# First projections one step behind the scale's chunks, and five weight tiles loaded after the last token tile

## What was changed

Waves of tile 0 are issued from chunk 8 on, ahead of each chunk, up to the row of two chunks before; all of them stand ahead of the square sums of tile 1. The five weight tiles for later move behind the load of tile 3, with a wait for its second quarter, and the other two buffers of the shift's ring are started one tile later.

```diff
     for m in range(KC):
+        if m >= 8:
+            waves(0, m - 1)          # issue wave(0, k) for all k < m - 1 not issued yet
         chunk(m)
...
         if m == 12:
             x_load(1, extra=[None if dry else P.ops[-1]])
-        if m in (14, 15):
-            n_stat(1, 2 * m - 28)
-            n_stat(1, 2 * m - 27)
-        if m in (13, 14):
-            n_sq(1, 2 * m - 26)
-            n_sq(1, 2 * m - 25)
-        if m >= 10:
-            for _ in range(3):
-                if done < m:
-                    wave(0, done)
-                    done += 1
+    waves(0, KC)
+    for q in range(4):
+        n_sq(1, q)
+        n_stat(1, q)
     n_rstd(1)
     x_load(2)
-    RH.start(0, 2)
-    dma("pool", qh[1](), src1(("A", I_Q + 1)), "qh1")
-    R1.start(3)
-    while done < KC:
-        wave(0, done)
-        done += 1
...
         if t == 1:
             x_load(3)
+            gate = [P.last_dma.get("xa1")]
+            dma("pool", qh[1](), src1(("A", I_Q + 1)), "qh1", extra=gate)
+            R1.start(3)
+            RH.start(0, 2)
...
-        if t == 1:
+        if t == 2:
             RH.start(2)
```

More of the change, by code:

```diff
@@ L832, in wave_out, with waves @@
         ev_k(0)(t)(b[1])
-    done = 0
+    nw = 0
+    def waves(t, upto):
+        nonlocal nw
+        while nw < upto:
+            wave(t, nw)
+            nw += 1
     for m in range(KC):
+        if m >= 8:
+            waves(0, m - 1)
         chunk(m)
```

## The computation

```python
cond = silu(c)
mod = cond @ w_mod + b_mod                      # six vectors of 2048: shift, scale, gate (mixer, MLP)
h = rmsnorm(x, g_pre_mix) * (1 + sc_a) + sh_a   # x: 2048 tokens x 2048 per core
proj = h @ w_in                                 # q, k, v and forget gate of 8 FoX heads; q, k, v of 8 SWA heads
mix = concat(fox(...), swa(...)) @ w_out
x = x + gt_a * rmsnorm(mix, g_post_mix)
h = rmsnorm(x, g_pre_mlp) * (1 + sc_m) + sh_m
x = x + gt_m * rmsnorm(relu(h @ w_up)**2 @ w_down, g_post_mlp)
```

## Baseline

| | |
|---|---|
| time, median of 3 (lowest to highest) | 3099.83 us (3097.11 to 3100.65) |
| span of the profiled execution, slowest core | 3098.5 us |
| spans of the eight cores | 3086.4 to 3098.5 us |
| PE busy over the span | 2898.8 us (94%) |

### Profiler output for the unedited kernel

One profiled execution on the slowest core, in us unless ns is written; L12 is line 12 of the kernel. 1 busy time (PEld: TensorE's weight loads), 2 busy tenths in 40 slices (PEclk: granted clock), 3 DMA queues, 4 the chain that ended last, 5 costly groups with the idle time before them and its releaser, 6 DMA issues.

```text
span 3098.5 us, 38921 instructions; the slowest of 8 cores (3086.4 to 3098.5 us)
## 1 busy us (share of the span) xinstructions
PE 2898.8 (94%) x15016; PEld 1371.8 (44%) x15016; DVE 929.4 (30%) x1489; ACT 750.9 (24%) x1224; POOL 469.1 (15%) x614
## 2 busy tenths in 40 slices
PE   2799999999998899999999999999999999999993
PEld 1336543565444444444444444444444444444441
DVE  1323455345555357641111000000233211000005
ACT  1312344554555345431111000000111111000000
POOL 1000100000001256520000111111000000111114
PEclk9899999999999999999999999999999999999997
DMA  9755655444548223454444455555788544444455
GB/s 185 214 88 112 103 92 92 72 72 72 92 72 143 69 109 123 143 116 75 76 76 80 87 90 97 99 97 94 167 189 185 92 77 75 76 77 79 75 102 197
DMA packets 99782, 327.92 MB, mean 106 GB/s; under 512 B 12144, under 2 KB 12272, under 8 KB 93200
## 3 DMA queue, kind: packets, MB, share of 16 engines
q0 software_dynamic: 58896, 213.97, 42.1%
q1 hardware_dynamic: 40704, 111.46, 10.6%
HBM read 497.32 MB, written 42.01 MB: 174 GB/s over the span
## 4 chain that ended last, share of the span: by engine, by line
PE 84%; DVE 5%; DMA 4%; ACT 3%; issue 3%; POOL 1%; SPq 0%; DVEq 0%; POOLq 0%; ACTq 0%
PE bank L387 84%; POOL acc L407 1%; DVE bank L407 1%; DMA xstA<-xP 1%; DMA xstB<-xP 1%; DMA rmod<-wMA 1%; ACT Pb L404 1%; DVE mixF L412 1%; DVE bank L412 1%; ACT rr L404 1%; DMA rsh<-wMB 0%; ACT sq L404 0%; ACT acc L404 0%; DVE sq L412 0%; DVE Y L407 0%
## 5 line engine op out<-in xcount | busy, mean ns | idle before, releaser
L387 PE MATMUL bank<-mix,rung 128*128 128x512 bf16 x4096 | 884.9, 379 | 0.0
L387 PE MATMUL bank<-a,rung 128*128 128x512 bf16 x4096 | 884.4, 379 | 0.0
L387 PEld LDWEIGHTS bank<-mix,rung 128*128 128x128 bf16 x4096 | 400.8, 98 | 484.3 <-issue 1.7
L387 PEld LDWEIGHTS bank<-a,rung 128*128 128x128 bf16 x4096 | 400.8, 98 | 483.3
L387 PE MATMUL bank<-hT,ring 128*128 128x512 bf16 x1536 | 404.0, 388 | 3.0 <-DVE sq L412 1.5
L418 DVE TENSOR_SCALAR bank<-bank 128x512 f32<-128x512 f32 x256 | 166.1, 695 | 637.6 <-PE bank L387 637.6
L404 ACT ACTIVATE a<-bank 128x512 bf16<-128x512 f32 x256 | 153.1, 598 | 693.1 <-DVE bank L418 693.1
L421 DVE COPY mixF<-bank 128x512 f32<-128x512 f32 x64 | 41.2, 686 | 842.8 <-PE bank L387 842.8
L404 ACT ACTIVATE Pb<-bank,Ctok 128x512 bf16<-128x512 f32 (+1 forms) x320 | 194.3, 626 | 292.1 <-DVE bank L407 289.6
L407 POOL TENSOR_TENSOR acc<-acc,sq 128x512 f32<-128x512 f32 x180 | 225.3, 1266 | 220.7 <-ACT sq L404 216.1
L387 PE MATMUL bank<-mix,WO 128*128 128x512 bf16 x1024 | 235.8, 384 | 13.8 <-ACT sq L404 12.5
(11 more groups left out here) (129 smaller groups left out, 1614.1 us busy)
## 6 DMA issues: line engine op xcount, KB each, us to landing
rung<-wU POOLq DMA_DIRECT2D x128, 512.0 KB, 5.3
rung<-wD POOLq DMA_DIRECT2D x128, 512.0 KB, 5.3
ring<-wMB POOLq DMA_DIRECT2D x64, 512.0 KB, 6.1
ring<-wA POOLq DMA_DIRECT2D x38, 512.0 KB, 6.3
Y<-xP SPq DMA_DIRECT2D x16, 1024.0 KB, 4.9
x1s<-Y SPq DMA_DIRECT2D x16, 1024.0 KB, 3.9
outP<-mixF SPq DMA_DIRECT2D x64, 256.0 KB, 3.0
rmod<-wMA POOLq DMA_DIRECT2D x16, 512.0 KB, 26.4
```

Of the source, the lines that this page charges most:

```text
L387: ins = e.matmul(o, lhsT=l, rhs=rh, start=st, stop=sp)
```

## Forecast, written ahead of the run

The prediction took transfers to bound the kernel up to about 120 us and PE everything behind. Tile 1 starting 14 us sooner, less 2 us for the clock, gives 3099.8 - 12 = 3088 us, range 3081 to 3095.

## Measured

Run time stayed within half a per cent, down by 0.36%.

The kernel became a little faster: 3086.75 to 3087.87 us, against 3095.14 to 3100.91 us before (median 3098.74 of 8). The ratio is 0.9964, with a 95% interval of 0.9951 to 0.9978, so 0.0036 x 3098.7 = 11 us less (7 to 15). Executions in which the cores of a die ran slower, at a lower granted clock, are left out of these times; cores 4 to 7 did so in the profiled execution of the changed kernel, so rows are read from core 3 and means are taken over cores 0 to 3, of all kernels alike.

What follows compares the result with a forecast made beforehand.

Steps and rivals of the forecast that it cites:

- The kernel is bound by its transfers up to about 120 us: Start of the kernel: DMA engines full up to about 120 us, PE busy half of the time or less.
- A weight tile costs 3.1 us of all engines: Load of tile 1: each 0.5 MB weight tile beside it takes 3.1 us of all engines, five take 15.4 us.
- The seven waves ahead of chunk 8: Tile 0: PE waits for their weights until about 65 us, so tile 1's load comes some 4 us later, about 86.
- Tile 1 is there at about 100 us: Start of tile 1: landed at about 100 us, some 6 us of norm work, first wave near 106 instead of 120.
- 2 us go back for the lower clock: Start of tile 1: 2 of the 14 us gained are given back for a lower clock after PE's idle stretch.
- The five tiles find room at 130 to 150 us: Later weights: they fit where a third of the DMA is used; everything behind is PE-bound and shifts whole, 12 us.
- The slower case of the prediction: Waves' weights land only at 68, PE runs them and tile 1's first rows at low clock: about 3104 us, chance 0.04.

## Afterwards

### Why the prediction was right

The main cause of the 11 us: the load of tile 1 no longer shares the DMA engines with five weight tiles that are needed much later. The chain's wait for it fell from 28.30 to 14.58 us on the same core, and this sets when everything behind starts. With the weights moved alone and the old order of work on PE, the kernel took 0.9962 (0.9946 to 0.9978) of the time before, no less of a gain than with the whole change (0.9964). With the whole change and only the wait of these weights taken away, it took 1.0009 (0.9997 to 1.0022).

The steps of the prediction, one by one (a tile's root is the `rstd` that ends its statistic; single times are of core 3):

- **The kernel is bound by its transfers up to about 120 us, PE being busy half of the time or less.** Right, though the rows before show PE busy up to 0.6 of the time.
- **A weight tile costs 3.1 us of all engines, five of them 15.4 us.** Right. Two of the five left early put the last quarter of tile 1 back by 6.4 us, 3.2 us each; all five account for 14.4 us between the kernels before and after, 2.9 us each.
- **The seven waves ahead of chunk 8 delay the load of tile 1 by some 4 us, to about 86.** Wrong: the load was issued at 80.23 us, against 81.15 before. The prediction took it that PE waits for the weights of the waves until about 65 us. The first seven waves need only the first of the two value tiles, and ran on from 61.40 us, when that one had landed. The kernel before stood still until the weights of chunk 10 landed at 68.1 us, so that PE, with seven waves already done by 71.5 us, had caught up with it at chunk 12.
- **Tile 1 is there at about 100 us and its first wave starts near 106 instead of 120.** Right to 2 or 3 us: the last square sum started at 97.64 and the first wave at 103.92 us, where it had started at 119.04. Of the 6 us by which the load was issued earlier than forecast, only these 2 to 3 were left, as it took 17 us to land and not 14.
- **2 us go back for the lower clock.** Right in kind, a little small. The first wave of tile 1 came 15.1 us earlier (119.04 to 103.92), but the root of tile 2 only 12.1 us earlier (144.04 to 131.99), so 3 us went back. All of them lie in the first three waves, which took 7.0 instead of 3.9 us: their matmuls took up to 0.63 instead of 0.38 us, and 0.5 us is a wait for a copy by VectorE. The two misses, start and loss, had opposite signs and by luck cancelled: -15 + 3 in place of -14 + 2.
- **The five tiles find room at 130 to 150 us, and everything behind is bound by PE and shifts whole.** Right in the main: the gain was 12.4 us at the root of tile 2, 11.6 at the first transpose of the forget gate, and 11 (7 to 15) at the end. The five tiles went sooner than forecast, from 116.2 us on, and the DMA share of 140 to 160 us was down to 0.18. From 131 to 255 us PE waited 0.7 us for transfers, against 1.3 us before.

The slower case of the prediction needed the weights of the waves as late as 68 us and the low clock both in these waves and in the first rows of tile 1. The clock part came in part, in the first three waves of tile 0 and of tile 1; the late weights did not.

The new order of the waves, which makes up most of the diff's lines, brought nothing, and the prediction did not ask what it is worth by itself. It counted on all waves of tile 0 being done when tile 1 lands, but with the weights moved alone tile 1 starts at 104.21 us, nearly as early as the 103.92 of the whole change, though two waves of tile 0 come between. With the new order and without the wait of the weights the root of tile 2 came 2.2 us later than before; with the old order and the weights moved alone it came 3.0 us earlier than with the whole change. The new order empties PE of work just while the root of tile 1 is taken, and the clock falls. These 3 us seem to reach the end of the kernel: with the weights moved alone seven of eight times were 3081.58 to 3083.48 us (the eighth 3102.03), against 3086.75 to 3087.87 us with the whole change, though the two were timed in separate series.

### What to carry to other kernels

Where the DMA engines are full at the start, count what shares them with the load that the chain waits for; each tile that is not needed yet costs its full engine time there, 2.9 to 3.2 us here. A later place in the program moves a transfer only if its queue has something to wait for; here it took an explicit wait on a later load. And a few matmuls kept back for a pause on a long chain (statistic, root, first row) can be worth more than finishing early. When a change has two parts, time each alone: here one part gave all of the gain and the other seems to have taken some 3 us of it back.

### What the runs showed of the hardware

How much a few matmul waves at the right moment are worth to the clock was not expected. In the whole change PE does little but four short statistics while tile 1 loads, and then has a pause of 2.37 us; the granted clock was 0.74 in 80 to 100 us and 0.75 in 100 to 120 us, and in the first two waves of tile 1 and part of the third a matmul took 0.58 to 0.63 us, which is the lower of the two levels, 1.2 instead of 2.4 GHz. With the weights moved alone four waves of tile 0 were still left, two ahead of the last two statistics and two in the pause: the granted clock was 1.00 in 100 to 120 us, and the same matmuls took 0.38 us. The Trainium skill, page "TensorE: Matmul & The Clock Gate", section "What's actually happening", says that a monitor sets the clock by how busy the engine has been recently; the rows of both kernels agree with it. From the root of tile 1 to that of tile 2 the old order took 28.0 to 28.3 us on each of cores 0 to 3, with the weights early or late, and the new one 29.7 to 30.8 us.

Transfers beside the load of tile 1 delayed it in proportion: the chain waited 14.58 us for it with none of the five weight tiles beside it, 20.87 us with two and 29.40 us with all five, about 3 us for each.
